# A hybrid decoder trunk: order of evictions and transposes in the mixer's tail, and unused products in TensorE's waits

## The chip, the core and the metric

The kernel runs on one core of one Trainium2 chip. The metric is the device time of one launch in microseconds, the median of several runs. Lower is better. All operands are fp32. TensorE (PE) multiplies matrices into eight banks of PSUM, VectorE (DVE) and ScalarE (ACT) read PSUM, GpSimd (POOL) works on SBUF and issues DMAs, SyncE (SP) issues DMAs. Each engine runs its own list of instructions in order, and waits on semaphores that other engines count up.

## What is computed

Two decoder layers over 256 tokens of 1024 features. Each layer has three token mixers in parallel, on one input projection, and one output projection:

```python
xn = rms_norm(h, norm1_g[layer]);  proj = xn @ w_in[layer]
qa, ka, va, qr, kr, vr, gr, us = jnp.split(proj, cuts, axis=-1)
ya = mixer_dilated(qa, ka, va, ...)     # softmax attention, 4 heads of 64
yr = mixer_retention(qr, kr, vr, gr, ...)  # (q k^T * decay) v, 4 heads, v of 128
yc = mixer_ssm(us, ...)                 # S5: gelu(scan), times sigmoid(z @ glu_w + b)
h = h + concatenate([ya, yr, yc]) @ w_out[layer]
h = h + (swiglu if layer == 0 else moe_swiglu)(rms_norm(h, norm2_g[layer]))
```

Layer 0 ends in a dense SwiGLU of width 2816, layer 1 in the two best of eight experts of width 3584.

## The kernel before, in words

The program is one `trunk`, with one list of instructions for each engine, written out by hand. Weights come through a ring of buffers (`ringA`, later `ringM`). Each product of a weight is done in three parts (`three`, lines 1508 to 1512): ScalarE makes a rounded high part of each tile (`high_l`, L789), VectorE the rest (`low_l`, L1014), and TensorE adds high*high, high*low and low*high. A loop over `l` runs the mixer of both layers; between them stand the SwiGLU units of layer 0, behind them the experts.

The tail of the mixer, in which the change lies, runs in this order. The semaphores named set it.

- TensorE, lines 1581 to 1604: `turn_qk` transposes attention's q and k into banks 2 and 3 (after `qk_ready` from VectorE, L1113), the attention scores go to banks 0 to 3 (L1600, L1601), then `turn_qk` turns retention's q and k into banks 4 and 5 (after `qr_ready`). In layer 1 the last block of the input projection lies between the first two.
- TensorE, L1606 to L1619: after `toep_in` (DMAs of POOL, L708) and `hs_ready` (VectorE, L1150) the S5 products fill bank 7.
- ScalarE, L850 to L860: it waits for `negm_ready` (VectorE's row maxima, L1162), does eight exponentials in place on `E` (L855), and then evicts banks 4 and 5 into `qkT` (L859). Gelu of bank 7 follows (L863), with a table load of its own. The table load of a function stands where the profile shows it, under the line of the function.
- The S5 rows go to HBM and back: POOL (L713) and SP (L383) write `G` to `scratch_y`, POOL reads it as `zk` (L716), `z_in`.
- TensorE, L1621 to L1638: retention products into banks 4, 5, 0, 1 (L1629, L1630; they wait for all four evictions of `qkT` and for two of the masked scores); then, after `p_ready` (VectorE's product of `E` with the counts, L1166), the transposes of `E` into banks 2 and 3 (L1637), which ScalarE evicts as `PT` (L867).
- VectorE, L1174 to L1177: retention products times the decay, `AT` (L1176).
- TensorE, L1640 to L1669: the retention value products (L1645, L1648) after `AT_ready`; the S5 rows turned into bank 3 (L1655) after `z_in`; the attention's value products (L1665, L1668).
- ScalarE evicts bank 3 as `zT` (L870). TensorE does the S5 gate products (L1675) after `zT_ready`, then turns the mixed rows into banks 0 to 2 (L1684) after `mixed_ready` (VectorE, L1203 and L1212). ScalarE does the sigmoids (L873), VectorE the S5 rows' product and parts (L1219 to L1225) and the rest of the mixed rows (L1235, L1237), `mixL_ready`.
- TensorE: the output projection (L1689 on, through `three`).

`keep_on` (L1486) issues products whose result nobody reads, into a bank that is free at that place:

```python
def keep_on(bank, n):
    for _ in range(n):
        m(bank, xnh[:, 0, 0:P], xnh[:, 0:2, :].rearrange("p a b -> p (a b)"), start=True, stop=True)
```

Before the change it stands in `norm_turn` (8 products, before the norms but the first) and twice in the routing of layer 1.

Of the kernel before, what the change touches and what calls it, by code (L numbers as in the profile page):

```python
# [28 lines left out]
ACT = mybir.ActivationFunctionType  # L29
# [4 lines left out]
NT = SEQ // P  # L34
# [84 lines left out]
def trunk(nc, a, out):  # L119
# [24 lines left out]
    with ExitStack() as ctx:  # L144
# [4 lines left out]
        PB = [psum[:, b, :] for b in range(8)]  # L149
# [43 lines left out]
        qkT = take("qkT", 8, SEQ)  # L193
# [14 lines left out]
        zk = take("zk", 2, 256)  # L208
# [54 lines left out]
        def C(name, *shape):  # L263
            o, n = CO[name]
            v = cst[:, o:o + n]
            if len(shape) > 1:
                names = "abcd"[:len(shape)]
                v = v.rearrange(f"p ({' '.join(names)}) -> p {' '.join(names)}",
                                **{k: s for k, s in zip(names, shape)})
            return v  # L270
# [10 lines left out]
        ident = C("ident")  # L281
# [17 lines left out]
        proj_ready, u_ready = sem("proj_ready"), sem("u_ready")  # L299
# [6 lines left out]
        gelu_ready, y_out, z_in = sem("gelu_ready"), sem("y_out"), sem("z_in")  # L306
        xT_ps, xk_ready = sem("xT_ps"), sem("xk_ready")
        y_out_sp, zT_ps, zT_ready = sem("y_out_sp"), sem("zT_ps"), sem("zT_ready")
        glu_ps, sgm_ready, mixS_ready = sem("glu_ps"), sem("sgm_ready"), sem("mixS_ready")
        sq_ready, ssq_ready, rq_ready = sem("sq_ready"), sem("ssq_ready"), sem("rq_ready")  # L310
        qk_ready, qr_ready, qkT_ps, qkT_ready = sem("qk_ready"), sem("qr_ready"), sem("qkT_ps"), sem("qkT_ready")
        s_ps, s_masked, negm_ready, exp_ready, p_ready = (
            sem("s_ps"), sem("s_masked"), sem("negm_ready"), sem("exp_ready"), sem("p_ready"))
        pT_ps, PT_ready, att_ps = sem("pT_ps"), sem("PT_ready"), sem("att_ps")
# [434 lines left out]
        def _(act):  # L749
            lk = Steps(act, act_step)  # L750
            s = nc.scalar
# [64 lines left out]
            for l in range(2):  # L816
                PR = 12 * l
# [29 lines left out]
                if l:  # L847
                    blk(l, 3)

                for t in range(NT):  # L850
                    for hh in range(HEADS):
                        if t == 0 and hh == 0:
                            act.wait_ge(negm_ready, l + 1)
                        c0, c1 = (0, 128) if t == 0 else (128, 384)
                        s.activation(E[:, hh, c0:c1], E[:, hh, c0:c1], ACT.Exp,  # L855
                                     bias=st[:, 88 + 4 * t + hh:89 + 4 * t + hh]).then_inc(exp_ready, 1)
                for q in range(2):
                    act.wait_ge(qkT_ps, 4 * l + 2 + q + 1)
                    s.activation(qkT[:, 4 + 2 * q:6 + 2 * q, :].rearrange("p a b -> p (a b)"), PB[4 + q],  # L859
                                 ACT.Copy).then_inc(qkT_ready, 1)  # L860

                act.wait_ge(y_ps, l + 1)
                s.activation(G.rearrange("p a b -> p (a b)"), PB[7], ACT.Gelu_apprx_tanh).then_inc(gelu_ready, 1)  # L863
# [617 lines left out]
        def _(pe):  # L1481
            m = nc.tensor.matmul
            tr = nc.tensor.transpose
            pe.wait_ge(cst_in, 16)

            def keep_on(bank, n):  # L1486
                for _ in range(n):
                    m(bank, xnh[:, 0, 0:P], xnh[:, 0:2, :].rearrange("p a b -> p (a b)"), start=True, stop=True)

            def norm_turn(n):  # L1490
                if n:
                    keep_on(PB[3], 8)
                for q in range(4):
                    for c in range(2):
                        for t in range(NT):
                            if q == 0 and c == 0:
                                pe.wait_ge(xs1_ready if t else xs0_ready, n + 1)
                            kc = 2 * q + c
                            last = tr(PB[q][:, 256 * c + 128 * t:256 * c + 128 * t + 128],  # L1499
                                      xs[:, t, kc * P:(kc + 1) * P], ident)  # L1500
                    last.then_inc(nT_ps, 1)
# [35 lines left out]
            for l in range(2):  # L1537
                PR = 12 * l
# [12 lines left out]
                for q in range(4):  # L1551
                    if q >= 2:
                        pe.wait_ge(prepT_ev, 4 * l + q - 1)
                    for k in range(4):
                        last = tr(PB[6 + q % 2][:, 128 * k:128 * k + 128],
                                  Wpre[:, 4 * q + k, :, :].rearrange("p a b -> p (a b)"), ident)
# [3 lines left out]
                for k in range(4):  # L1560
                    for q in range(4):
                        gq = 4 * q + k
                        last = m(PB[7][32 * q:32 * q + GC, 128 * k:128 * k + 128], Bb1[:, gq, :],
                                 V[:, gq, 0:CH, :].rearrange("p a b -> p (a b)"), start=True, stop=True)
# [3 lines left out]
                for q in range(4):  # L1568
                    for j in range(4):
                        last = m(PB[6][NCH * j:NCH * (j + 1), 128 * q:128 * q + 128], U[:, 4 * q + j, :],  # L1570
                                 Wl[:, 4 * q + j, :], start=True, stop=True)
# [4 lines left out]
                for q in range(4):  # L1576
                    last = tr(PB[6][:, 128 * q:128 * q + 128], xk[:, 128 * q:128 * q + 128], ident)
# [3 lines left out]
                def turn_qk(c0, bank):  # L1581
# [4 lines left out]
                                      proj[:, t, col:col + 128], ident)  # L1586
                    last.then_inc(qkT_ps, 1)

                pe.wait_ge(qk_ready, 4 * (l + 1))
                pe.wait_ge(proj_ready, PR + 6)  # L1590
                turn_qk(QC, 2)
                turn_qk(QC + 256, 3)
                if l:
# [3 lines left out]
                for hh in range(HEADS):  # L1597
                    lo = 64 * (hh % 2)
                    q_, k_ = qkT[lo:lo + 64, hh // 2, :], qkT[lo:lo + 64, 2 + hh // 2, :]
                    m(PB[hh][:, 0:128], q_[:, 0:128], k_[:, 0:128], start=True, stop=True)  # L1600
                    m(PB[hh][:, 128:384], q_[:, 128:256], k_, start=True, stop=True).then_inc(s_ps, 1)  # L1601
                pe.wait_ge(qr_ready, 4 * (l + 1))
                turn_qk(QR, 4)
                turn_qk(KR, 5)

                pe.wait_ge(toep_in, 16 * CH * (l + 1))  # L1606
                pe.wait_ge(hs_ready, l + 1)
                for q in range(4):
                    for own in (True, False):
                        for j in range(4):  # L1610
                            gq = 4 * q + j
                            y_ = PB[7][NCH * j:NCH * (j + 1), 128 * q:128 * q + 128]
                            if own:
                                last = m(y_, U[:, gq, :], Mt[:, gq, :, :].rearrange("p a b -> p (a b)"),
                                         start=True, stop=False, skip_group_check=True)
                            else:
                                last = m(y_, Hs[:, gq, 0:NCH], V[:, gq, 1:CH + 1, :].rearrange("p a b -> p (a b)"),
                                         start=False, stop=True, skip_group_check=True)
# [29 lines left out]
                            last = m(o, AT[:, hh, 256:384], proj[:, 1, c0:c0 + RV], start=False, stop=True)  # L1648
                    last.then_inc(ry_ps, 1)

                pe.wait_ge(z_in, 16 * (l + 1))
                pe.wait_ge(PT_ready, 4 * (l + 1))
                for f in range(2):
                    for t in range(NT):
                        last = tr(PB[3][:, 256 * f + 128 * t:256 * f + 128 * t + 128],  # L1655
                                  zk[:, t, 128 * f:128 * f + 128], ident)
                last.then_inc(zT_ps, 1)

                pe.wait_ge(gelu_ready, l + 1)
                pe.wait_ge(PT_ready, 4 * (l + 1))  # L1660
                for t in range(NT):
                    for hh in range(HEADS):
# [4 lines left out]
                        if t:  # L1667
                            last = m(o, PT[:, hh, 256:384], proj[:, 1, c0:c0 + HD], start=False, stop=True)  # L1668
                last.then_inc(att_ps, 1)  # L1669

                pe.wait_ge(zT_ready, l + 1)
                gw = R(l, "gluw", 2, 256)
# [7 lines left out]
                for q in range(3):  # L1680
                    for c in range(2):
                        for t in range(NT):
                            cc = 2 * q + c
                            last = tr(PB[q][:, 256 * c + 128 * t:256 * c + 128 * t + 128],  # L1684
                                      xs[:, t, cc * P:(cc + 1) * P], ident)
                    last.then_inc(mT_ps, 1)

                pe.wait_ge(sgm_ready, 2 * (l + 1))
                for j in range(4):  # L1689
# [238 lines left out]
```

## Time and profile before

| | us |
|---|---|
| median of 3 runs | 1474.57 |
| lowest, highest | 1473.18, 1476.25 |
| the profiled execution's own time | 1475.25 |
| its span, first to last instruction | 1473.4 |
| TensorE busy in the span | 1386.3 (94%) |
| VectorE, ScalarE, GpSimd busy | 1175.5, 953.8, 156.1 |
| mean granted TensorE clock | 0.976 of 2.4 GHz |

The span is what the profile shows; the time has 1.85 us more around it. A row of the chain of waits gives a start, a length and what ran; a row of an engine's timeline gives the same, and in brackets how long the engine had been idle and who released it. A row of a stretch gives, for each engine, busy time and number of instructions, and then the granted clock: 1.00 is 2.4 GHz, 0.50 is 1.2 GHz. A product of two fp32 operands stands as two instructions, a transpose as one.

### The profile page before, as it was taken

What the parts mean: (1) busy time and instruction counts of PE and PEld (TensorE: products, weight loads), DVE (VectorE), ACT (ScalarE), POOL (GpSimd) and SP (SyncE); (2) the same over time, 40 slices, a digit from 0 to 9 for tenths busy, and PEclk for the clock granted to TensorE, in tenths of its full rate; (3) what the DMA queues carried; (4) which work ended last, traced back from release to release, by engine and by line L of the source; (5) the groups of instructions that cost most, each with busy time, mean ns of one, the idle gap of its engine ahead of it and who ended that gap; (6) DMA issues with size and microseconds to landing.
All of it is one profiled execution on the core that took longest, in us unless ns stands there. A gap on an engine that the chain in (4) does not pass through costs nothing.

```text
span 1473.4 us, 19675 instructions
## 1 busy us (share of the span) xinstructions
PE 1386.3 (94%) x7127; PEld 1170.5 (79%) x7127; DVE 1175.5 (80%) x1042; ACT 953.8 (65%) x843; POOL 156.1 (11%) x190
## 2 busy tenths in 40 slices
PE   6958999999979799999999999999999999999994
PEld 6747898998767688888878888888888887888883
DVE  5894578545583798988888898889898888889885
ACT  5533543434552677877777787787787777777772
POOL 4940428000310100000000000000000000000001
PEclk9968999999998999999999999999999999999998
DMA  7532587884651899999999999999999999999992
GB/s 279 178 79 77 167 255 235 256 256 151 191 137 60 306 394 393 349 387 395 383 345 394 396 337 396 396 335 395 393 347 390 395 381 345 394 395 343 395 386 103
DMA packets 203072, 449.01 MB, mean 305 GB/s; under 512 B 12144, under 2 KB 35152, under 8 KB 202864
## 3 DMA queue, kind: packets, MB, share of 16 engines
q1 hardware_dynamic: 200304, 441.18, 82.6%
q0 software_dynamic: 2720, 7.21, 2.1%
q8 instruction: 27, 0.44, 0.1%
q14 instruction: 21, 0.17, 0.0%
HBM read 427.78 MB, written 19.40 MB: 303 GB/s over the span
## 4 chain that ended last, share of the span: by engine, by line
PE 81%; DVE 6%; POOL 4%; DMA 4%; ACT 3%; issue 1%; SPq 0%; ACTq 0%; POOLq 0%; DVEq 0%
PE psum L1510 26%; PE psum L1512 26%; PE psum L1511 25%; PE psum L1828 2%; DVE wlo L1336 1%; DVE llo L1014 1%; ACT whi L940 1%; DMA par<-in_params 1%; DMA ringA<-in_ffn_w_down 1%; DMA scratch_y<-G 1%; DMA ringA<-in_ffn_w_gate 1%; ACT L940 1%; PE psum L1499 1%; PE psum L1675 0%; POOL zT L587 0%
## 5 line engine op out<-in xcount | busy, mean ns | idle before, releaser
L1336 DVE TENSOR_TENSOR wlo<-ringM,whi 128x2048 fp32r<-128x2048 f32 x240 | 547.7, 2292 | 87.6 <-ACT whi L940 87.6
L940 ACT ACTIVATE whi<-ringM 128x2048 fp32r<-128x2048 f32 x240 | 458.3, 1915 | 91.1 <-PE psum L1512 91.0
L1510 PE MATMUL psum<-whi,xgh 128*128 128x512 f32 x896 | 354.3, 395 | 6.5 <-DVE wlo L1336 6.5
L1512 PE MATMUL psum<-whi,xgl 128*128 128x512 f32 x896 | 349.3, 390 | 0.0
L1511 PE MATMUL psum<-wlo,xgh 128*128 128x512 f32 x896 | 348.7, 389 | 0.0
L1336 DVE TENSOR_TENSOR wlo<-ringA,whi 128x2048 fp32r<-128x2048 f32 x96 | 219.4, 2291 | 16.6 <-ACT whi L940 15.9
L1014 DVE TENSOR_TENSOR llo<-ringA,lhi 128x1024 fp32r<-128x1024 f32 x122 | 146.4, 1242 | 103.1 <-ACT lhi L789 102.6
L789 ACT ACTIVATE lhi<-ringA 128x1024 fp32r<-128x1024 f32 x122 | 122.5, 1054 | 151.0 <-PE psum L1512 107.6
L1510 PEld LDWEIGHTS psum<-whi,xgh 128*128 128x128 f32 x896 | 168.3, 188 | 42.5 <-DVE wlo L1336 9.5
L940 ACT ACTIVATE whi<-ringA 128x2048 fp32r<-128x2048 f32 x96 | 184.0, 1917 | 19.9 <-PE psum L1512 19.9
L1512 PEld LDWEIGHTS psum<-whi,xgl 128*128 128x128 f32 x896 | 168.1, 188 | 35.9
L1511 PEld LDWEIGHTS psum<-wlo,xgh 128*128 128x128 f32 x896 | 168.4, 188 | 33.3
L1510 PE MATMUL psum<-whi,mhh 128*128 128x512 f32 x448 | 175.1, 391 | 0.0
L1512 PE MATMUL psum<-whi,mhl 128*128 128x512 f32 x448 | 174.4, 389 | 0.0
L1511 PE MATMUL psum<-wlo,mhh 128*128 128x512 f32 x448 | 174.3, 389 | 0.0
L1510 PE MATMUL psum<-xnh,lhi 128*128 128x256 f32 x384 | 108.9, 284 | 0.0
L1511 PE MATMUL psum<-xnl,lhi 128*128 128x256 f32 x384 | 108.7, 283 | 0.0
L1512 PE MATMUL psum<-xnh,llo 128*128 128x256 f32 x384 | 108.7, 283 | 0.0
L740 POOL TENSOR_TENSOR st<-st 128x8 f32<-128x8 f32 x1 | 0.2, 198 | 956.2 <-DMA scratch_rows<-yb 956.2
L1512 PEld LDWEIGHTS psum<-whi,mhl 128*128 128x128 f32 x448 | 84.1, 188 | 17.6
L1511 PEld LDWEIGHTS psum<-wlo,mhh 128*128 128x128 f32 x448 | 84.1, 188 | 17.2
L1510 PEld LDWEIGHTS psum<-whi,mhh 128*128 128x128 f32 x448 | 84.1, 188 | 17.2
(279 smaller groups left out, 1685.0 us busy)
## 6 DMA issues: line engine op xcount, KB each, us to landing
ringM<-in_moe_w_up SPq DMA_DIRECT2D x96, 1024.0 KB, 9.5
ringM<-in_moe_w_down SPq DMA_DIRECT2D x80, 1024.0 KB, 8.4
ringM<-in_moe_w_gate SPq DMA_DIRECT2D x64, 1024.0 KB, 9.4
ringA<-in_moe_w_gate SPq DMA_DIRECT2D x48, 1024.0 KB, 8.3
ringA<-in_moe_w_down SPq DMA_DIRECT2D x32, 1024.0 KB, 9.2
ringA<-in_w_in SPq DMA_DIRECT2D x20, 1024.0 KB, 5.2
ringA<-in_moe_w_up SPq DMA_DIRECT2D x16, 1024.0 KB, 6.9
ringA<-in_ffn_w_gate SPq DMA_DIRECT2D x11, 1024.0 KB, 7.4
```

The lines of the kernel that those rows point to most:

```text
L740: lk.link(g.tensor_tensor(st[:, 0:8], st[:, 72:80], st[:, 72:80], ALU.mult))
L789: s.activation(lhi[k % RL][:, part], ringA[k % RA][:, part], ACT.Copy).then_inc(lhi_ready, 1)
L940: s.activation(whi[:, mt % RS, :], ringM[mt % RM], ACT.Copy).then_inc(whi_ready, 1)
L1014: v.tensor_tensor(llo[k % RL][:, part], ringA[k % RA][:, part], lhi[k % RL][:, part].bitcast(F32), ALU.subtract).then_inc(llo_ready, 1)
L1336: v.tensor_tensor(wlo[:, mt % RS, :], ringM[mt % RM], whi[:, mt % RS, :].bitcast(F32), ALU.subtract).then_inc(wlo_ready, 1)
L1499: last = tr(PB[q][:, 256 * c + 128 * t:256 * c + 128 * t + 128], xs[:, t, kc * P:(kc + 1) * P], ident)
L1510: m(o, ah, bh, start=start, stop=False, skip_group_check=True)
L1511: m(o, ah, bl, start=False, stop=False, skip_group_check=True)
L1512: return m(o, al, bh, start=False, stop=stop, skip_group_check=True)
L1828: last = tr(PB[6][:, 128 * k:128 * k + 128], mh[:, u % 2, 128 * k:128 * k + 128], ident)
```

## The change

ScalarE's two evictions of the turned retention rows stand ahead of the eight exponentials, no longer behind them. TensorE turns the S5 rows behind the attention's value products, no longer ahead of them. In layer 0 unused products stand at three places of TensorE's list (8 into bank 2, 18 into bank 5, 10 into bank 7), each ahead of a wait for VectorE. In both layers two unused products of the fp32 identity and 512 columns of the decay constants go to bank 3, behind the turning of the mixed rows. The wait for `proj_ready` stands ahead of that for `qk_ready`.

```diff
--- before.py
+++ after.py
@@ -847,6 +847,11 @@
                 if l:
                     blk(l, 3)
 
+                for q in range(2):
+                    act.wait_ge(qkT_ps, 4 * l + 2 + q + 1)
+                    s.activation(qkT[:, 4 + 2 * q:6 + 2 * q, :].rearrange("p a b -> p (a b)"), PB[4 + q],
+                                 ACT.Copy).then_inc(qkT_ready, 1)
+
                 for t in range(NT):
                     for hh in range(HEADS):
                         if t == 0 and hh == 0:
@@ -854,10 +859,6 @@
                         c0, c1 = (0, 128) if t == 0 else (128, 384)
                         s.activation(E[:, hh, c0:c1], E[:, hh, c0:c1], ACT.Exp,
                                      bias=st[:, 88 + 4 * t + hh:89 + 4 * t + hh]).then_inc(exp_ready, 1)
-                for q in range(2):
-                    act.wait_ge(qkT_ps, 4 * l + 2 + q + 1)
-                    s.activation(qkT[:, 4 + 2 * q:6 + 2 * q, :].rearrange("p a b -> p (a b)"), PB[4 + q],
-                                 ACT.Copy).then_inc(qkT_ready, 1)
 
                 act.wait_ge(y_ps, l + 1)
                 s.activation(G.rearrange("p a b -> p (a b)"), PB[7], ACT.Gelu_apprx_tanh).then_inc(gelu_ready, 1)
@@ -1487,6 +1488,10 @@
                 for _ in range(n):
                     m(bank, xnh[:, 0, 0:P], xnh[:, 0:2, :].rearrange("p a b -> p (a b)"), start=True, stop=True)
 
+            def keep_on_f32(bank, n):
+                for _ in range(n):
+                    m(bank, ident, C("decay")[:, 0:512], start=True, stop=True)
+
             def norm_turn(n):
                 if n:
                     keep_on(PB[3], 8)
@@ -1586,8 +1591,10 @@
                                       proj[:, t, col:col + 128], ident)
                     last.then_inc(qkT_ps, 1)
 
+                pe.wait_ge(proj_ready, PR + 6)
+                if l == 0:
+                    keep_on(PB[2], 8)
                 pe.wait_ge(qk_ready, 4 * (l + 1))
-                pe.wait_ge(proj_ready, PR + 6)
                 turn_qk(QC, 2)
                 turn_qk(QC + 256, 3)
                 if l:
@@ -1599,11 +1606,15 @@
                     q_, k_ = qkT[lo:lo + 64, hh // 2, :], qkT[lo:lo + 64, 2 + hh // 2, :]
                     m(PB[hh][:, 0:128], q_[:, 0:128], k_[:, 0:128], start=True, stop=True)
                     m(PB[hh][:, 128:384], q_[:, 128:256], k_, start=True, stop=True).then_inc(s_ps, 1)
+                if l == 0:
+                    keep_on(PB[5], 18)
                 pe.wait_ge(qr_ready, 4 * (l + 1))
                 turn_qk(QR, 4)
                 turn_qk(KR, 5)
 
                 pe.wait_ge(toep_in, 16 * CH * (l + 1))
+                if l == 0:
+                    keep_on(PB[7], 10)
                 pe.wait_ge(hs_ready, l + 1)
                 for q in range(4):
                     for own in (True, False):
@@ -1648,14 +1659,6 @@
                             last = m(o, AT[:, hh, 256:384], proj[:, 1, c0:c0 + RV], start=False, stop=True)
                     last.then_inc(ry_ps, 1)
 
-                pe.wait_ge(z_in, 16 * (l + 1))
-                pe.wait_ge(PT_ready, 4 * (l + 1))
-                for f in range(2):
-                    for t in range(NT):
-                        last = tr(PB[3][:, 256 * f + 128 * t:256 * f + 128 * t + 128],
-                                  zk[:, t, 128 * f:128 * f + 128], ident)
-                last.then_inc(zT_ps, 1)
-
                 pe.wait_ge(gelu_ready, l + 1)
                 pe.wait_ge(PT_ready, 4 * (l + 1))
                 for t in range(NT):
@@ -1668,6 +1671,13 @@
                             last = m(o, PT[:, hh, 256:384], proj[:, 1, c0:c0 + HD], start=False, stop=True)
                 last.then_inc(att_ps, 1)
 
+                pe.wait_ge(z_in, 16 * (l + 1))
+                for f in range(2):
+                    for t in range(NT):
+                        last = tr(PB[3][:, 256 * f + 128 * t:256 * f + 128 * t + 128],
+                                  zk[:, t, 128 * f:128 * f + 128], ident)
+                last.then_inc(zT_ps, 1)
+
                 pe.wait_ge(zT_ready, l + 1)
                 gw = R(l, "gluw", 2, 256)
                 for j in range(2):
@@ -1684,6 +1694,7 @@
                             last = tr(PB[q][:, 256 * c + 128 * t:256 * c + 128 * t + 128],
                                       xs[:, t, cc * P:(cc + 1) * P], ident)
                     last.then_inc(mT_ps, 1)
+                keep_on_f32(PB[3], 2)
 
                 pe.wait_ge(sgm_ready, 2 * (l + 1))
                 for j in range(4):
```

## Rows read from the trace of the kernel before

**Rows 1.** Busy us by stage: length, PE, PEld, DVE, ACT, POOL, granted clock, DMA

```profile
0.00:156.00 156.00, 117.73 (x689) 98.71 (x689) 106.31 (x186) 69.41 (x104) 71.84 (x97) 0.89 0.48 149
384.00:481.00 97.00, 82.01 (x508) 68.34 (x506) 60.23 (x119) 41.71 (x67) 13.63 (x18) 0.91 0.41 119
481.00:1473.40 992.40, 962.89 (x4407) 794.74 (x4407) 867.59 (x567) 739.99 (x545) 10.13 (x9) 0.99 0.98 366
```

**Rows 2.** Chain that ended last, layer 0's mixer: start us, us, what

```profile
101.89 2.87 ACT E L855 x8
104.77 0.96 ACT qkT L859 x2
...
105.75 1.28 ACT L863
...
116.41 0.66 PE psum L1655 x4
...
120.58 3.53 PE psum L1675 x8
...
128.10 0.47 PE psum L1510
```

**Rows 3.** The same chain in layer 1's mixer

```profile
428.42 0.96 ACT qkT L859 x2
...
440.06 1.11 PE psum L1655 x4
...
446.19 3.53 PE psum L1675 x8
...
453.70 0.76 PE psum L1510
```

**Rows 4.** TensorE in order of time, layer 0: start, us, what [idle before]

```profile
81.99 1.09 PE L1585 MATMUL psum<-cst,proj 128*128 128x128 f32 x8 [2.51 <-DVE proj L1113]
...
92.72 1.97 PE L1585 MATMUL psum<-cst,proj 128*128 128x128 f32 x8 [6.25 <-DVE proj L1113]
97.97 0.66 PE L1614 MATMUL psum<-Mt,U 128*32 128x128 f32 x8 [3.28 <-DVE Hs L1150]
...
105.78 1.23 PE L1629 MATMUL psum<-qkT 64*128 64x256 f32 x4 [4.17 <-ACT qkT L859]
...
108.81 3.02 PE L1637 MATMUL psum<-cst,E 128*128 128x128 f32 x12
```

**Rows 5.** The same for TensorE in layer 1

```profile
422.06 1.09 PE L1585 MATMUL psum<-cst,proj 128*128 128x128 f32 x8
...
429.43 1.23 PE L1629 MATMUL psum<-qkT 64*128 64x256 f32 x4 [4.39 <-ACT qkT L859]
...
449.50 1.56 PE L1684 MATMUL psum<-cst,xs 128*128 128x128 f32 x12
```

**Rows 6.** The same columns for six short stretches of the mixers' tails

```profile
105.80:111.70 5.90, 5.90 (x29) 5.04 (x30) 4.72 (x8) 3.28 (x5) 1.78 (x2) 0.50 0.89 214
111.80:114.50 2.70, 2.70 (x25) 2.54 (x23) 0.89 (x4) 0.49 (x1) 0.73 (x1) 1.00 0.04 8
...
128.85:132.20 3.35, 3.35 (x9) 2.63 (x8) 1.00 (x3) 0.00 (x0) 0.00 (x0) 0.50 0.02 5
429.40:432.60 3.20, 3.17 (x17) 2.79 (x18) 3.10 (x5) 1.87 (x2) 1.02 (x2) 0.50 0.82 312
...
440.10:449.60 9.50, 9.50 (x37) 8.68 (x38) 3.01 (x9) 1.88 (x2) 1.03 (x1) 0.50 0.01 2
453.70:456.50 2.80, 2.80 (x7) 2.22 (x8) 1.75 (x5) 0.00 (x0) 0.00 (x0) 0.50 0.00 0
```

**Rows 7.** VectorE in order of time, layer 0

```profile
104.80 1.76 DVE L1166 TENSOR_TENSOR E<-E,cst 128x1536 f32<-128x1536 f32 x1 [0.68 <-ACT E L855]
...
108.68 1.95 DVE L1176 TENSOR_TENSOR AT<-psum,cst 128x384 f32<-128x384 f32 x4
```

**Rows 8.** Groups by line, 60 to 230 us: count, busy us, mean ns, idle before

```profile
L1488 PE MATMUL psum<-xnh 128*128 128x512 f32 x8 | 2.0, 389 | 0.0
```

## Prediction

> **What bounds the kernel now.** I read the busy time by stage first [rows 1]. Through the expert layer TensorE is busy for 963 of 992 us at a granted clock of 0.99; the change touches nothing there. In the two mixer stretches (the first 156 us and the 97 us from 384) the mean clock is 0.89 and 0.91 and TensorE has gaps. So I then read the chain of waits through the tail of each mixer, and TensorE's timeline and clock beside it.
>
> The reader should see one serial line in layer 0 [rows 2]: the eight exponentials end at 104.77, then ScalarE evicts the two banks of turned retention rows (0.96 us), loads the Gelu table, and the S5 rows travel through HBM. They are back at 116.4. TensorE then turns them, does the attention's value products, and starts the S5 gate products, whose last part ends at 124.11 (120.58 + 3.53). The first product of the output projection starts at 128.10, 3.99 us after that. Layer 1 repeats it [rows 3]: eviction at 428.42, turns at 440.06, gate products ended at 449.72, projection at 453.70 (3.98 us after).
>
> Beside this line TensorE waits, and pays for it in clock. It stands idle 4.17 us [rows 4] and 4.39 us [rows 5] because the retention products need those two evictions. Then it works at half clock (1.2 GHz): 5.9 us in layer 0 from 105.8, 3.2 us in layer 1 from 429.4, and after the next pause, for the S5 rows, for 9.5 us from 440.1 in layer 1 [rows 6]. The projection too begins at half clock, for 3.35 and 2.8 us [rows 6].
>
> **Part 1, the evictions ahead of the exponentials.** ScalarE's two evictions leave the line: 0.96 us in each layer [rows 2, 3]. In their new place they must be over, with the Exp table load behind them (priced by the line's Gelu load, 1.28 us: 105.75 to 107.03 is what lies between eviction and Gelu), before the exponentials start. In layer 0 the turns start at 92.72 and take 1.97 us [rows 4], so all is done near 96.6, against 101.89. In layer 1 the turns end at 423.15 [rows 5]; half the evictions (0.5) and 1.3 us make 425.0, and the exponentials start at 425.55 (428.42 less their 2.87) [rows 2, 3]. That cover is half a us; without it up to 0.5 us is lost. I count 0.
>
> The S5 rows' transfers, on POOL's and SP's queues, start 0.97 us earlier: back at 115.4 and 439.1. If the transfers give all of that away they are back as now; in part 2 this does not decide.
>
> The retention products now follow the S5 products at once, instead of at 105.78 and 429.43. They are then out of the way of the transposes of the exponentials, which need only the DVE product that ends at 106.56 (104.80 + 1.76) [rows 7]. What is late next is DVE's decay product, 1.95 us from 108.68: unmoved, as DVE was busy up to it. It ends at 110.63, 5.86 us after the exponentials; the same distance in layer 1 gives 434.28. So the retention value products can start at 110.7 and 434.3; in layer 0 the transposes now hold them to 111.8 (108.81 + 3.02) [rows 4].
>
> **Part 2, S5 rows turned behind the attention's value products.** The value products (retention's 12, then attention's 12, each run as 2 instructions) become one run of work without the pause for the S5 rows. What it costs: the eviction of the turned S5 rows was hidden by the attention products and now stands bare before the gate products. One bank is half of the 0.96 us that two take [rows 2], and I add 0.2 for handing on there and back: 0.7 us. Queued behind the new place of the wait are the gate products and the turning of the mixed rows, and ScalarE's sigmoids and the projection wait for them.
>
> The sum hangs on the clock of this run. Prices at full clock: retention products 2.7 us (25 instructions in the 2.70 us from 111.8) [rows 6]; attention products have the same count and half the columns, and I take the same 2.7; turns 0.66 [rows 2]. At half: attention 5.0 (441.17 to 446.19), turns 1.11 [rows 3], retention products have no such row, and twice 2.7 or the attention's 5.0 bound them: I take 5.2. Gate products were only seen at half, 3.53 plus the overlap, 3.7; at full I estimate half of that, 1.9.
> - All at full, layer 0: 110.7 + 2.7 + 2.7 + 0.7 + 0.7 + 1.9 = 119.4; with the tail of 4.0 the projection starts at 123.4, a gain of 4.7. Layer 1: 434.3 + 8.7 = 443.0, so 447.0, a gain of 6.7.
> - All at half: 110.7 + 5.2 + 5.0 + 1.1 + 0.7 + 3.7 = 126.4, so 130.4, a loss of 2.3; layer 1: 450.0, so 454.0, a loss of 0.3.
>
> TensorE resumes at 106.6 (layer 1: 430.3) at half clock, as now after its idle stretch, and must wait about 1 us for DVE between the transposes and the value products. Now the clock rises 5.9 and 3.2 us after work resumed [rows 6]. Counted from the value products, that is at their end; counted from the transposes, in their first half. I take the later: retention products at half, all behind at full. Layer 0: 110.7 + 5.2 + 2.7 + 0.7 + 0.7 + 1.9 = 121.9, projection at 125.9, **gain 2.2**. Layer 1: 434.3 + 11.2 = 445.5, projection at 449.5, **gain 4.2**.
>
> **Part 3, unused products.** Layer 0's 8, 18 and 10 stand in gaps of 2.51, 6.25 and 3.28 us [rows 4]. Eight such take 2.0 us at full clock [rows 8], so the three take 2.0, 4.2 and 2.4 and are hidden. At half they take twice that and run over by about 1.0 to 2 us each; the cover is that the exponentials start only at 101.89 and the S5 products need to be over only at 106 (Gelu's new start). Between 0 and some 0.4 us; I count 0.
>
> The two unused fp32 products ahead of the projection, in both layers, have 512 columns each: together as many as the four gate products of 256, so 1.9 us at full, 3.7 at half. The mixed rows' turning takes 1.56 us [rows 5], 3.5 in all, inside the tail of 4.0: no delay, 0.5 us to spare. For that they keep TensorE at work where it now idles. If the clock then stays, the projection's 3.35 and 2.8 us at half clock go, half of each: **gain 1.6 and 1.4**. The ends are 0 and this.
>
> On this the Trainium skill ("TensorE: Matmul & The Clock Gate", Part 4) says that transposes don't count as TensorE work for the clock. Row and rule differ: from 108.81 to 111.83 TensorE did nothing but transposes [rows 4], the clock was half up to 111.7, and 1.00 from 111.8 [rows 6]. By the rule the turning of the mixed rows would not hold the clock, the 3.0 us of this part would be missing, and the sum would be that of rival B.
>
> **Sum.** 2.2 + 4.2 + 1.6 + 1.4 = 9.4 us. The profiled execution took 1475.25 us (span 1473.4), 0.7 above the median 1474.57. 1475.25 - 9.4 = 1465.9, and on the median's level 1465.2.
>
> **Rivals.**
> A, the clock rises early or never falls: all at full, 4.7 + 6.7 + 3.0 = 14.4, so 1460.2. For it: continuous work rose after 3.2 us in layer 1. Against: the idle stretch before the transposes stays, 4 to 5 us.
> B, the unused products don't hold the clock: the sum without 3.0, so 1468.2. For it: two products are little and the projection has always begun low. Against: the transposes' row above.
> C, attention's products leave the clock at half up to the gate products. For it: layer 1 now works 9.5 us at half through exactly these [rows 6]. Layer 0: 110.7 + 5.2 + 5.0 + 1.1 + 0.7 + 1.9 = 124.6, projection at 128.6, less 1.6: gain 1.1. Layer 1: 448.2, so 452.2: 1.5 + 1.4. Together 4.0: 1470.6.
> D, slower: at half clock the unused products hold the projection. Turning (3.0, as the twelve transposes at half [rows 4]) and products (3.7) make 6.7 us behind the gate products, against a tail of 4.0; it decides from 4.0 on. With all at half, 126.4 + 6.7 = 133.1 and 450.0 + 6.7 = 456.7: 5.0 and 3.0 lost, 1482.6. Against it: the clock always rose in such a long run of work.
> E, the change does not reach the end: the earlier evictions only shift the pause (transfers late by as much, clock lost elsewhere): 1474.
>
> **Chances.** Forecast 0.55, A 0.13, B 0.13, C 0.09, D 0.04, E 0.06. The forecast itself reaches some 2.5 us to both sides (the clock's rise falls anywhere in the retention products). 1460 to 1470.5 holds the forecast, A, B and about half of C, 0.85, less the spread at the edges. A measurement here can tell about 0.2%, 2.9 us. All of forecast, A, B and C are faster than that: 0.89 with part of C at the edge; same 0.06; slower 0.05.
>
> **What would show it.** Right: no table load or eviction between the exponentials and the Gelu load; retention products at once behind the S5 products; no idle TensorE between the two value products; projection starting 2 to 4 us earlier in each layer, with its products 0.23 us apart from the start. Wrong: value or gate products at half clock throughout, the projection waiting for the unused products instead of DVE, or the S5 rows landing later than the attention's products end.

## The result and the profile after

The changed kernel takes 1466.05 us (median of 5; 1464.83 to 1468.14) where the kernel before takes 1474.57 beside it: 0.994 of it, 95% interval 0.9921 to 0.9958, 8.5 us faster. The profiled execution took 1465.89 us, span 1464.0, so 9.4 us less span than before.

The chain of waits of the changed kernel, layer 0's tail (start us, us, what):

```profile
100.90 2.88 ACT E L860 x8
...
107.68 1.96 DVE AT L1177 x4
109.69 2.50 PE psum L1656 x10
...
114.23 1.06 PE psum L1668 x10
...
116.86 0.46 PE psum L1677 x4
117.34 0.61 ACT zT L871
117.99 2.01 PE psum L1685 x8
...
123.99 0.47 PE psum L1515
```

Beside [rows 2] the evictions, the Gelu load and the whole way through HBM are gone from the chain. It now runs from the exponentials through VectorE to the value products, which TensorE works without a break, the turned S5 rows (L1677) behind them. Their eviction (L871) stands bare, as foreseen. The gate products, 3.7 us before, take 2.01.

The same chain in layer 1 [rows 3]:

```profile
429.20 2.50 PE psum L1656 x10
...
434.38 1.06 PE psum L1668 x10
...
438.14 2.01 PE psum L1685 x8
...
444.13 0.47 PE psum L1515
```

TensorE's timeline in layer 0, against [rows 4]:

```profile
78.40 1.97 PE L1489 MATMUL psum<-xnh 128*128 128x512 f32 x8
...
84.51 4.37 PE L1489 MATMUL psum<-xnh 128*128 128x512 f32 x18
91.72 1.19 PE L1590 MATMUL psum<-cst,proj 128*128 128x128 f32 x8 [2.84 <-DVE proj L1114]
93.12 3.90 PE L1489 MATMUL psum<-xnh 128*128 128x512 f32 x10 [0.21 <-DMA Mt<-Kall]
96.96 0.43 PE L1625 MATMUL psum<-Mt,U 128*32 128x128 f32 x8
...
105.62 3.02 PE L1648 MATMUL psum<-cst,E 128*128 128x128 f32 x12 [5.10 <-DVE E L1167]
...
121.39 1.88 PE L1493 MATMUL psum<-cst 128*128 128x512 f32 x4
```

The idle 4.17 us ahead of the retention products has become 5.10 us ahead of the transposes. Here is the clock (the columns of [rows 1]):

```profile
105.70:108.60 2.90, 2.90 (x12) 2.05 (x12) 2.83 (x5) 1.47 (x3) 1.78 (x2) 0.50 1.18 286
109.70:113.20 3.50, 3.50 (x17) 3.50 (x18) 0.89 (x4) 0.00 (x0) 0.73 (x1) 0.52 0.19 40
113.40:117.20 3.80, 3.80 (x36) 3.67 (x34) 2.86 (x18) 0.00 (x0) 0.97 (x2) 1.00 0.11 43
...
124.00:129.00 5.00, 5.00 (x22) 4.17 (x23) 1.74 (x5) 0.00 (x0) 0.00 (x0) 1.00 0.00 0
...
429.20:433.90 4.70, 4.70 (x22) 4.70 (x23) 0.89 (x4) 0.00 (x0) 0.73 (x1) 0.50 0.16 26
...
444.20:449.20 5.00, 5.00 (x22) 4.13 (x23) 1.68 (x5) 0.00 (x0) 0.00 (x0) 1.00 0.00 0
```

Transposes and most of the retention value products run at 1.2 GHz, all that follows at 2.4, the first products of the projection too, which began at half before [rows 6].

The span's 9.4 us by stretch, each the difference of two rows of the traces:

| stretch | before | after | gained | forecast |
|---|---|---|---|---|
| start to layer 0's last exponential | 104.77 | 103.77 | 1.0 | 0 |
| to the projection, layer 0 (the tail) | 23.34 | 20.22 | 3.1 | 2.2 |
| to the last residual sum (ended 152.47, 146.73) | 24.37 | 22.74 | 1.6 | 1.6 |
| to layer 1's last exponential | 275.95 | 276.55 | -0.6 | 0 |
| to the projection, layer 1 (the tail) | 25.29 | 20.85 | 4.4 | 4.2 |
| to the last residual sum (477.77, 466.91) | 24.07 | 22.78 | 1.3 | 1.4 |
| to the end | 995.63 | 997.09 | -1.5 | 0 |

The four stretches with a forecast gain gave 10.4 us; the three others, forecast at 0, took 1.1 back. Two of these three hold moved evictions, and the first layer 0's unused products as well, so they are not untouched; but such stretches vary by as much from run to run. From the start to layer 0's last exponential the kernels below took 103.8 to 105.3 us (the changed kernel once more: 105.26, so the gain of 1.0 did not come again), and from layer 1's projection to the end the kernel before, the changed one and those below took 1019.7 to 1022.2.

### The profile page after: what moved, and what is told of

Its sections match the earlier page's. It is cut to its first block, busy times and chain, and to the rows that moved or that the text cites. A ratio compares the mean times of both kernels' runs of the same rounds, so it can differ in the third digit from the quotient of the medians.

```text
span 1464.0 us, 19759 instructions
## 1 busy us (share of the span) xinstructions
PE 1392.5 (95%) x7171; PEld 1173.2 (80%) x7171; DVE 1176.4 (80%) x1042; ACT 953.9 (65%) x843; POOL 156.0 (11%) x190
## 4 chain that ended last, share of the span: by engine, by line
PE 80%; DVE 7%; POOL 4%; DMA 3%; ACT 3%; issue 1%; SPq 0%; ACTq 0%; POOLq 0%; DVEq 0%
PE psum L1515 25%; PE psum L1517 25%; PE psum L1516 25%; DVE llo L1015 2%; DMA ringA<-in_ffn_w_down 2%; PE psum L1839 2%; DVE wlo L1337 1%; ACT whi L941 1%; DMA par<-in_params 1%; PE psum L1504 1%; ACT L941 1%; PE psum L1656 0%; POOL zT L587 0%; POOL sgm L588 0%; PE psum L1810 0%
```

## The experiments

The theory, "clock": what the tail gained is TensorE's clock in one unbroken run of value and gate products. The first rival, "waits": only the work taken off the line counts. All kernels below are edits of the changed one or of the one before. Each ratio is to the kernel before on the same chip: evict_alone, swap_alone, no_evict and no_swap ran on one chip, again, no_f32, no_l0 and fill on another, and so did each later pair. The tail is the projection's first product less the end of the last exponential; retention is the length of its value products. Both are us of the one execution that was profiled, while the ratio comes from all executions.

| run | ratio to before, 95% | retention, layer 0 and 1 | tail, layer 0 and 1 |
|---|---|---|---|
| before | 1 | 2.92, 2.88 | 23.34, 25.29 |
| changed | 0.994 (0.9921 to 0.9958) | 4.55, 5.18 | 20.22, 20.85 |
| again | 0.993 (0.9903 to 0.9957) | 4.46, 4.91 | 20.13, 20.58 |
| evict_alone | 0.9945 (0.993 to 0.9961) | 2.94, 4.73 | 23.19, 20.08 |
| swap_alone | 0.9944 (0.9924 to 0.9963) | 2.85, 2.85 | 19.08, 20.18 |
| no_evict | 0.9927 (0.9902 to 0.9952) | 3.07, 2.93 | 19.68, 20.89 |
| no_swap | 0.9947 (0.993 to 0.9964) | 2.95, 2.94 | 23.29, 25.34 |
| no_f32 | 0.9925 (0.99 to 0.995) | 5.22, 2.95 | 20.89, 18.60 |
| no_l0 | 0.9944 (0.9923 to 0.9966) | 4.61, 2.95 | 20.27, 18.86 |
| fill | 0.9925 (0.9899 to 0.9951) | 4.44, 4.57 | 20.11, 20.24 |
| fill_both | 0.9908 (0.9883 to 0.9932) | 2.95, 2.95 | 18.62, 18.63 |
| fill_mid | 0.9933 (0.9908 to 0.9959) | 2.84, 2.84 | 20.14, 19.69 |
| both_no_f32 | 0.9926 (0.9907 to 0.9946) | 2.95, 2.95 | 18.61, 18.59 |
| both_no_l0 | 0.9932 (0.9912 to 0.9953) | 2.84, 2.95 | 20.26, 19.31 |

### One part alone

Evictions alone, on the kernel before:

```diff
+                for q in range(2):
+                    act.wait_ge(qkT_ps, 4 * l + 2 + q + 1)
...
                 for t in range(NT):
                     for hh in range(HEADS):
                         if t == 0 and hh == 0:
                             act.wait_ge(negm_ready, l + 1)
```

> The kernel before with the evictions ahead of the exponentials alone: S5 rows turned at their old place, no unused products added. Theory 'clock' (what counts is TensorE's clock in the run of value and gate products): retention's value products at half clock end at 115.9 and 439.5 on the time of before, when the S5 rows are back (115.4, 439.1), so there is no pause; turns 0.7, attention 2.7, gate 1.9 at full clock, the bare eviction hidden again; projection 2.9 us earlier in layer 0 and 4.9 in layer 1, beginning at half clock as before. In all 7.8 us faster than before, about 1466.8. Theory 'waits' (only the work taken off the line counts): 0.96 us in each layer, 1.9 us faster, about 1472.7.

Turning order alone:

```diff
-                pe.wait_ge(z_in, 16 * (l + 1))
...
                 last.then_inc(att_ps, 1)
+                pe.wait_ge(z_in, 16 * (l + 1))
```

> The kernel before with the S5 rows turned behind the attention's value products alone: evictions behind the exponentials, no unused products added. Clock: the retention products and the transposes bring the clock up as they did before the change, so both value products and the gate products run at full clock without a pause: 111.6 + 2.9 + 2.7 + 0.7 + 0.7 + 1.9 = 120.5 in layer 0 and 434.4 + 8.9 = 443.3 in layer 1; projection 3.6 and 6.4 us earlier, 10.0 us faster in all, about 1464.6. Waits: the pauses of 1.9 and 2.8 us go and the bare eviction of 0.7 comes in each layer, 3.3 us faster, about 1471.3.

Measured 0.9945 and 0.9944, that is 8.1 and 8.3 us. "Waits" gave 1.9 and 3.3 and falls: both lie far outside the intervals (5.8 to 10.3 and 5.5 to 11.2 us of 1476). "Clock" gave 7.8 and 10.0 and stands. The two parts don't add: each alone brings about what the whole change brings, unused products included. In the tails alone the swap gains 9.4 us, the evictions 5.4 and the whole change 7.6.

Two details of "clock" missed in evict_alone. In its layer 0 the clock rose early, the retention products took 2.94 us, and so TensorE was done before the S5 rows were back, stood still again, and lost the clock in the attention's products; the tail is as long as before (23.19). In layer 1, retention at half clock for most of its 4.73 us, hardly a pause was left (0.38 us) and the tail is 5.2 us shorter. And its projection did not begin at half clock, though nothing fills the pause ahead of it. TensorE there in layer 0, and a stretch of the clock:

```profile
127.98 0.47 PE L1515 MATMUL psum<-lhi,xnh 128*128 128x512 f32 x1 [2.68 <-DVE xnl L1236]
```

```profile
128.79:129.79 1.00, 1.00 (x6) 0.83 (x5) 0.95 (x3) 0.00 (x0) 0.00 (x0) 1.00 0.06 16
```

In layer 1 it is the same behind 2.12 us. From its first product to the last residual sum the projection took 22.76 and 22.74 us, where the kernel before took 24.37 and 24.07. That is 2.9 us which "clock" had not counted, and layer 0's tail lacks nearly all of the 2.9 us which it had: that 8.1 came so near 7.8 is luck. Why the clock stayed up across these two pauses is open.

### The changed kernel less one part

```diff
@@ no_evict: L850 of the changed kernel @@
-                for q in range(2):
-                    act.wait_ge(qkT_ps, 4 * l + 2 + q + 1)
...
                                      bias=st[:, 88 + 4 * t + hh:89 + 4 * t + hh]).then_inc(exp_ready, 1)
+                for q in range(2):
+                    act.wait_ge(qkT_ps, 4 * l + 2 + q + 1)
```

> The changed kernel with the evictions put back behind the exponentials. Clock: as the swap alone, with the 3.0 us of the unused fp32 products on top: 13.0 us faster than before, about 1461.6, so some 4 us faster than the changed kernel, since the retention products then work right ahead of the transposes and the value products find full clock. Waits: the 0.96 us of each layer come back, 1.9 us slower than the changed kernel, about 1468.

```diff
@@ no_swap: the S5 rows @@
+                pe.wait_ge(z_in, 16 * (l + 1))
...
                 pe.wait_ge(gelu_ready, l + 1)
...
                 last.then_inc(att_ps, 1)
-                pe.wait_ge(z_in, 16 * (l + 1))
```

> The changed kernel with the S5 rows turned ahead of the attention's value products again. Clock: retention's value products at half clock end after the S5 rows are back, so nothing pauses, and the eviction of the turned rows (0.7 us) is hidden in each layer: 1.4 us faster than the changed kernel, about 1464.7 where that takes 1466.1. Waits: the pauses of 1.9 and 2.8 us come back less 0.7 each, 3.3 us slower than the changed kernel, about 1469.4.

no_evict measured 0.9927, 10.8 us below its kernel before (11.5 by the medians); "clock" had 13.0, "waits" some 7. Against the changed kernel (0.994, 0.993) the intervals overlap, so that it is faster without the moved evictions is not shown; that it is not slower by the 1.9 us of "waits" is likely. In its trace the retention products stand right ahead of the transposes, and the value products find 2.4 GHz in both layers (3.07, 2.93). What my number left out: with Gelu 0.97 us later the S5 rows are back only 12.3 us after the exponentials, and in layer 1 TensorE waits 0.84 us for them and the gate products fall to half clock (3.2 us).

no_swap measured 0.9947, neither 1.4 us faster than the changed kernel nor clearly 3.3 slower: both theories missed. TensorE's timeline of no_swap in layer 0, and the clock there:

```profile
106.69 3.02 PE L1648 MATMUL psum<-cst,E 128*128 128x128 f32 x12 [5.17 <-DVE E L1167]
110.76 1.38 PE L1656 MATMUL psum<-proj,AT 128*128 128x128 f32 x10 [1.04 <-DVE AT L1177]
...
115.76 0.66 PE L1666 MATMUL psum<-cst,zk 128*128 128x128 f32 x4 [2.06 <-DMA zk<-scratch_y]
116.26 1.78 PE L1676 MATMUL psum<-proj,PT 128*128 128x64 f32 x10
117.84 0.63 PE L1679 MATMUL psum<-proj,PT 128*128 128x64 f32 x2
...
120.82 3.31 PE L1686 MATMUL psum<-zT,par 128*128 128x256 f32 x8
```

```profile
108.84:109.84 1.00, 0.88 (x5) 0.47 (x3) 1.00 (x3) 0.58 (x2) 0.00 (x0) 0.50 1.29 102
...
110.84:111.84 1.00, 1.00 (x9) 1.00 (x10) 0.00 (x0) 0.00 (x0) 0.00 (x0) 1.00 0.30 60
```

The clock rose at the end of the transposes, the retention products ran at full clock, so the pause is there (2.06 us), and behind it two instructions take 0.43 us where they took 0.22: half clock through attention and gate. In these traces the order of before is thus good only where the retention products are slow. This trace is of the slowest of the kernel's eight executions; its times spread from 1465.6 to 1473.6, those of the changed kernel by 3.3 us. That the quicker ones had slow retention products would fit, but no trace shows it. What the swap does is seen beside it: it takes the pause for the S5 rows out of the run, but for 0.64 us in swap_alone's layer 1 and 0.84 in no_evict's.

### The unused products

> The changed kernel unaltered, beside the next three on one chip. Every theory: as before measured, 0.994 of the kernel before; value products 4.5 to 5.2 us from 5.9 us after the exponentials' end, projection 20.2 to 20.9 us after it in both layers.

```diff
@@ no_f32 @@
-                keep_on_f32(PB[3], 2)
@@ no_l0 @@
-                if l == 0:
-                    keep_on(PB[2], 8)
...
-                if l == 0:
-                    keep_on(PB[5], 18)
...
-                if l == 0:
-                    keep_on(PB[7], 10)
```

> The changed kernel without the two unused fp32 products ahead of the projection. Theory 'they hold the clock': the projection begins at half clock again for about 3 us in each layer, 1.6 and 1.4 us lost, 3.0 us slower than the changed kernel; the projection's first product itself stands where it stood. Theory 'the turning of the rows and the gate products hold it alone': same time as the changed kernel, full clock from the first product.

> The changed kernel without the 8, 18 and 10 unused products of layer 0. Theory 'hidden and without effect': scores and S5 products run slower by up to 2 us, but the exponentials start where they did, and the time is the same within 0.1%. Theory 'the clock carries through to the value products': the tail of layer 0 gets 1 to 3 us longer.

The changed kernel again: 0.993, tails 20.13 and 20.58. Without the fp32 products the time is no different (0.9925), although the trace shows what was expected; the projection's beginning, in both layers of no_f32:

```profile
126.00:129.40 3.40, 3.40 (x9) 2.62 (x10) 1.64 (x5) 0.00 (x0) 0.00 (x0) 0.50 0.00 0
443.60:446.80 3.20, 3.20 (x8) 2.52 (x9) 1.72 (x5) 0.00 (x0) 0.00 (x0) 0.50 0.00 0
```

It begins at half clock. But layer 1's retention products, whose code up to there is the same, took 2.95 us this time and not 5.18, and that gave 2 us back. So the value of this part is not to be had from the time of this run. The traces give it: from its first product to the last residual sum the projection took 24.36 and 24.30 us here, and 22.73 to 22.78 in all 18 layers of the nine traces with the fp32 products, whatever the tail before it. Without them it took 24.07 to 24.37 in eight layers of ten (before, swap_alone, no_f32 and both_no_f32); the other two are those of evict_alone. So the products were enough to keep the clock each time, and not always needed. no_l0 measured 0.9944, tail of layer 0 20.27 against 20.13 to 20.22: no effect within what the run can tell.

### Filling TensorE's gaps

```diff
+                keep_on(PB[6], 20 if l == 0 else 14)
                 pe.wait_ge(p_ready, l + 1)
```

> The changed kernel with 20 (layer 0) and 14 (layer 1) more unused products into bank 6 behind the retention products, where TensorE now idles 5.1 and 3.6 us. Theory 'clock': the transposes and the value products find full clock, retention's take 2.9 us for 4.5 and 5.2; the S5 rows come back 10.9 us after the exponentials, the attention's products end at 11.5, so no pause: projection some 1.6 and 2.3 us earlier after the exponentials, 3.9 us faster than the changed kernel, 0.9915 of the kernel before. Rival: what sets the retention products' pace is VectorE or their operands, and nothing moves; or the unused products overrun the wait and the transposes start later.

Missed: 0.9925, tails 20.11 and 20.24. TensorE of fill, layer 0, and the clock there:

```profile
101.93 4.83 PE L1489 MATMUL psum<-xnh 128*128 128x512 f32 x20
107.19 0.87 PE L1649 MATMUL psum<-cst,E 128*128 128x128 f32 x6 [0.42 <-DVE E L1167]
108.31 0.93 PE L1649 MATMUL psum<-cst,E 128*128 128x128 f32 x6 [0.25 <-ACT PT L868]
111.25 2.50 PE L1657 MATMUL psum<-proj,AT 128*128 128x128 f32 x10 [2.01 <-DVE AT L1177]
```

```profile
107.20:109.20 2.00, 1.75 (x12) 1.24 (x12) 1.97 (x3) 1.23 (x4) 1.66 (x2) 1.00 1.05 392
...
111.30:113.50 2.20, 2.20 (x10) 2.20 (x11) 0.13 (x1) 0.00 (x0) 0.41 (x1) 0.50 0.14 26
```

The transposes now run at full clock and end sooner, which makes the pause behind them, until VectorE's decay product, 2.01 us long (1.05 at half clock); behind it the clock is at half. So I filled that pause too, with and without the first filling:

```diff
@@ fill_both: as fill, and; fill_mid: this alone @@
+                keep_on(PB[6], 8)
                 pe.wait_ge(AT_ready, 4 * (l + 1))
```

> The fill kernel with 8 more unused products into bank 6 between the transposes of the exponentials and the wait for the retention value products, in both layers. In the fill run the clock was full up to the end of the transposes and fell in the 2.0 us pause behind them. Theory 'the pause lowers it': without that pause retention's value products run at full clock, 5.9 to 8.9 us after the exponentials' end, attention's to 11.5, the S5 rows are back at 10.9 to 11.7; projection 18.6 to 18.9 us after the exponentials' end, as one layer of the run without fp32 products showed (18.60), for 20.1 to 20.9: about 3.3 us faster than the changed kernel, 0.991 of the kernel before. Rival 'transposes lower it themselves': the clock falls all the same, the 8 products take 3.4 us at half clock, overrun the pause and hold the value products: 1 to 2 us slower in each layer.

> The changed kernel with only those 8 unused products between the transposes of the exponentials and the retention value products. The transposes then run at half clock and end 4.9 us after the exponentials; the 8 take 3.4 us at half and end at 8.3, where the value products could start at 5.9. Theory 'an unused product at half clock in a short wait costs': value products 2.4 us late, of which an earlier rise of the clock gives back 1 to 2; projection 0.5 to 1.2 us later in each layer than in the changed kernel, 1 to 2.4 us slower in all. Rival: the clock rises early enough to pay for them, same time or faster.

TensorE of fill_both, layer 0:

```profile
101.91 4.83 PE L1489 MATMUL psum<-xnh 128*128 128x512 f32 x20
...
108.97 2.09 PE L1489 MATMUL psum<-xnh 128*128 128x512 f32 x8
111.23 1.38 PE L1658 MATMUL psum<-proj,AT 128*128 128x128 f32 x10 [0.16 <-DVE AT L1177]
...
117.93 1.99 PE L1687 MATMUL psum<-zT,par 128*128 128x256 f32 x8 [0.69 <-ACT zT L871]
...
123.94 0.47 PE L1515 MATMUL psum<-lhi,xnh 128*128 128x512 f32 x1 [0.72 <-DVE xnl L1236]
```

As expected: retention 2.95 us in both layers, tails 18.62 and 18.63, ratio 0.9908, median 1463.46. That the pace was the clock, and that fill lost it to the pause behind the transposes, is thereby shown; the rivals (VectorE's pace; transposes that lower it) fall. It has the lowest ratio here, though its interval (0.9883 to 0.9932) still meets that of the changed one (0.9921 to 0.9958). Nor do the traces show the gain in the whole: the profiled execution's span is 1463.7 us, for 1464.0, although its two tails are 3.8 us shorter. Start to layer 0's last exponential took 1.6 us more, layer 1's projection to the end 2.3 more.

fill_mid was not slower (0.9933; tails 20.14, 19.69). TensorE there, layer 0:

```profile
108.88 3.18 PE L1489 MATMUL psum<-xnh 128*128 128x512 f32 x8
111.90 1.27 PE L1657 MATMUL psum<-proj,AT 128*128 128x128 f32 x10
```

The 8 products run over, and the value products start 1.6 us late; but they then take 2.84 us, for 4.55. The late start and the higher clock cancel: the theory's loss of 0.5 to 1.2 us came in neither layer, the rival was right.

Last, in fill_both, where the clock is full throughout, each kind of unused product was taken out again (the edits of no_f32 and no_l0):

> The kernel with both gaps filled (fill_both), without the two unused fp32 products ahead of the projection. There the value products ran at full clock in both layers, so the projection's clock stands alone. Theory 'they hold the clock': projection starts 18.6 us after the exponentials as in fill_both and runs at half clock for 3 to 3.5 us, 1.6 to 1.8 us lost in each layer, 3.3 us slower than fill_both, about 0.993 of the kernel before. Rival: with a warm tail the clock outlasts the pause ahead of the projection, same time as fill_both, 0.991.

> The kernel with both gaps filled, without the 8, 18 and 10 unused products of layer 0. Theory 'hidden and without effect': the 20 behind the retention products bring the clock up by themselves, layer 0's projection starts 18.6 us after the exponentials as in fill_both, same time within 0.1%. Rival: without them the 20 run at half clock (8.5 us in a wait of 5.1), hold the transposes by up to 3 us, and layer 0's tail gets 1 to 3 us longer.

both_no_f32: tails 18.61 and 18.59, as in fill_both, and the projection at half clock; its chain in layer 0:

```profile
123.58 0.47 PE psum L1515
124.05 0.23 PE psum L1516
124.27 0.24 PE psum L1517
...
124.84 0.43 PE psum L1516
...
127.40 0.43 PE psum L1516
...
128.16 0.23 PE psum L1515
```

Two rows 0.23 apart are followed by 0.43 up to 127.8: some 1.6 us lost in that layer (24.37 us to the last residual sum for 22.77; layer 1: 24.32 for 22.77). The ratio, 0.9926 for 0.9908, is 2.6 us apart, near the 3.3 expected, but the intervals overlap; the trace shows the mechanism, the times don't settle the size.

both_no_l0: 0.9932; layer 0's tail 20.26 for 18.62, as the rival had it, though not by its path: the 20 took 4.84 us there, not 8.5 at half clock. Scores, S5 and most of the retention products run at half clock, the retention products end 2.7 us later, counted from the end of the exponentials, than in fill_both, the 20 follow them and hold the transposes to 4.0 us after the exponentials for 1.8. By these traces, one each, layer 0's products are worth nothing in the changed kernel and 1.6 us once the gap behind is filled. Layer 1, where nothing was taken out, had a tail of 19.31 for 18.63, so some of that may be chance.

## Why the prediction was right, point by point

- *The evictions' new place.* Right. They and the Exp load end 6.1 us ahead of the exponentials in layer 0 and 0.37 us in layer 1, where the prediction had half a us. ScalarE's timeline in layer 1:

```profile
417.65 1.08 ACT L852 ACTIVATE qkT<-psum 128x512 f32<-128x512 f32 x2 [0.48 <-PE psum L1590]
418.75 1.28 ACT L860 ACT_TABLE_LOAD   x1
420.40 2.88 ACT L860 ACTIVATE E<-E,st 128x128 f32<-128x128 f32 x8 [0.37 <-DVE st L1163]
```

- *The clock of the run.* Right in kind: TensorE resumed at half, retention at half, all behind at full. Its time was 4.55 and 5.18 us for the 5.2 taken in both; attention 2.8 for 2.7, gate 2.0 for 1.9, the bare eviction 0.69 for 0.7. The term mis-sized is layer 0's: 2.2 us forecast, 3.1 measured, 0.65 of it because the clock rose before the last retention products. Which of A's and the forecast's cases comes is not a property of the kernel. The changed kernel (twice), no_f32, no_swap and layer 1 of no_l0 have the same code up to there; in these nine layers retention took 4.46 to 5.22 us five times and 2.94 to 2.95 four times, case A. That the profiled execution had the forecast's case in both layers was in part luck.
- *The unused fp32 products.* Right: 1.88 us, 0.72 us to spare, the projection at full clock, 1.6 and 1.3 us. Rival B did not come. The Trainium skill ("TensorE: Matmul & The Clock Gate", Part 4) says that transposes do not count as TensorE work for the clock in the same way. The prediction's row against this does not settle it, as retention products ran right ahead of those transposes (105.78 to 108.81). But no_swap's trace disagrees with the rule, and the measurement decides: behind 5.17 us of idling, twelve transposes began at half clock (0.50), and the clock was 1.00 behind them with no other work between; in layer 1 of no_swap, no_f32 and no_l0 it went the same way. Whether the turning of the rows alone would hold the clock for the projection these runs don't tell: without the products a pause of 2.4 us follows it.
- *Layer 0's unused products.* The cost, nothing, was right. That they would run at full clock failed for the last ten: the clock fell in the 2.84 us after the 18, and the ten, mostly at half clock (0.63 from 93.2 to 97.0), took 3.90 us for 2.4, up to the S5 products.
- *The credit to each part.* Not asked for, and implied wrongly: the sum reads as if the moved evictions opened the way. The single parts show that the swap alone, without the unused products, brings as much, and that the moved evictions trade an idle stretch ahead of the retention products for one ahead of the transposes.
- *The sum.* 9.4 us of span forecast and measured, in part by luck: the four stretches gave 10.4, and what the others took back varies by as much; by the medians the gain is 8.5.

## What to carry to other kernels

When a tail of small products runs at half clock, look first for the pauses inside the run, not at the engine that ends each wait: two edits that each remove one pause did not add up here. An order that waits for a transfer between two groups of products was good only while the first group was slow; put the waiting piece behind both. With both pauses ahead of the value products filled, fill_both and both_no_f32 had tails of 18.6 us in both layers; with one of the two filled the tails were 19.7 to 20.2. Read the tails from more than one trace: the same code had either clock.

## What was not expected of the hardware

The same instructions of the same kernel ran at different clocks from one execution to another: layer 1's twelve retention value products took 5.18 and 4.91 us in two executions of the changed kernel, and 2.94 to 2.95 in no_f32, no_l0 and no_swap, which do not differ from it in layer 1 up to there. Where it was short, the clock had risen by the end of the transposes, after nothing but these. With both pauses filled (fill_both, both_no_f32) it was 2.95 each time, in both layers. Nor did the length of a pause settle the clock behind it: it fell behind 2.01 us (fill), 2.06 us (no_swap) and, in no_evict's layer 1, behind waits of 0.84 and 0.69 us, and it stayed up across 2.12 and 2.68 us in evict_alone. What decides is open.
